# An intra-chunk decay tree whose score levels are joined two by two, on tiles of 32 keys

### What is the reference?

```python
h = rmsnorm(x, norm1_g); proj = einsum('btd,de->bte', h, w_in)      # 1024 tokens, 1024 -> 6144
# pool_in, pool_gate, q, f_logit, i_in, rec_gate: 1024 columns each
y_pool = causal_multiscale_pool(pool_in, ...) * silu(pool_gate)      # windows 2, 4, 8, 16
f = lb + (1 - lb) * sigmoid(f_logit)
q, k, v, G = silu(q), 1 - f, i_in, cumsum(log(f))                    # 8 heads of 128
A[t, s] = sum_d q[t, d] * k[s, d] * exp(G[t, d] - G[s, d])           # s <= t
o = A v + (q exp(G)) S
y_rec = (rmsnorm(o) * rec_norm_g) * silu(rec_gate)
out = rmsnorm(x + concat(y_pool, y_rec) @ w_out, final_norm_g)
```

### What does the change do?

Sizes 2 and 4, and 8 and 16, are one step each, so seven steps stand where nine stood. In a joined step K is scaled only up to m, and three sets of queries meet it: the m level's, the 2m level's for the later half of the keys' block, and the 2m level's times one more block total for the earlier half. The sets are written to `moved` (over `FS[0]` and half of `FS[1]`), two by ScalarE and one by VectorE, in a new step `slots` just behind the tree step before. Each head then has four products of 32 keys under 48 queries, each to its own 32 partitions of `T1`. VectorE's masked copy of a joined step is twelve copies of 32 partitions. Levels 32 and 64 load only the 32 or 64 keys used (16 products and 8), and level 64's copy has no mask. `state 1 1` moves ahead of `level 0`.

```diff
+TILE = 32
+MERGED = (2, 8)
+MERGED_AT = 3
+ALONE = {2: 1, 5: 32, 6: 64}
...
-    + own("rg", 0, 1) + [("level", 0), ("state", 1, 1), ("V", 1, 2, 0, 4), ("level", 1), ("pairs", 1), ("V", 1, 2, 4, 8), ("level", 2)]
-    + own("rg", 2, 3, 4) + [("state", 1, 2), ("tok", 5), ("V", 1, 3, 0, 4), ("level", 3), ("V", 1, 3, 4, 8)]
-    + own("rg", 5) + [("level", 4)] + own("rg", 6, 7) + [("rgout",), ("state", 1, 3), ("V", 1, 4, 0, 4), ("level", 5), ("V", 1, 4, 4, 8)]
-    + out(0, 1, 2) + [("state", 1, 4), ("level", 6), ("V", 1, 5, 0, 4), ("level", 7), ("V", 1, 5, 4, 8)]
-    + out(3, 4, 5) + [("state", 1, 5), ("level", 8), ("V", 1, 6, 0, 6), ("read", 0), ("V", 1, 6, 6, 8)]
+    + own("rg", 0, 1) + [("state", 1, 1), ("level", 0), ("V", 1, 2, 0, 4), ("level", 1), ("pairs", 1), ("V", 1, 2, 4, 8), ("level", 2), ("slots", 0)]
+    + own("rg", 2, 3, 4) + [("state", 1, 2), ("tok", 5), ("V", 1, 3, 0, 4), ("level", 3), ("slots", 1), ("V", 1, 3, 4, 8)]
+    + own("rg", 5, 6, 7) + [("rgout",), ("state", 1, 3), ("V", 1, 4, 0, 4), ("level", 4), ("V", 1, 4, 4, 8)]
+    + out(0, 1, 2) + [("state", 1, 4), ("V", 1, 5, 0, 4), ("level", 5), ("V", 1, 5, 4, 8)]
+    + out(3, 4, 5) + [("state", 1, 5), ("level", 6), ("V", 1, 6, 0, 6), ("read", 0), ("V", 1, 6, 6, 8)]
...
+            def slots(i):
+                m = MERGED[i]
+                act.wait_ge(tree, merged_base(i))
+                act.wait_ge(*((lvl_done, MERGED_AT + i) if i else (kq_low, 2)))
+                act.activation(slot(0, m), slot_queries(m), ACT.Copy).then_inc(slot_a, 1)
+                act.wait_ge(tree, merged_base(i) + 1)
+                act.activation(slot(1, 2 * m), slot_queries(2 * m), ACT.Copy).then_inc(slot_b, 1)
+
...
+            def queries_up(m):
+                dve.tensor_tensor(pair_half(Q[:], m, 0), pair_half(Q[:], m, 0), pair_total(m, 1).to_broadcast([P, D // (2 * m), m]),
+                                  ALU.mult).then_inc(tree, 1)
+
+            def keys_up(m):
+                dve.tensor_tensor(pair_half(K, m, 1), pair_half(K, m, 1), pair_total(m, 0).to_broadcast([P, D // (2 * m), m]),
+                                  ALU.mult).then_inc(tree, 1)
+
+            def slots(i):
+                m, base = MERGED[i], merged_base(i)
+                dve.wait_ge(tree, base)
+                dve.wait_ge(slot_a, i + 1)
+                queries_up(m)
+                total_up(m)
+                dve.wait_ge(tree, base + 2)
+                if i:
+                    dve.wait_ge(lvl_done, MERGED_AT + i)
+                later = TOT[m].rearrange("p (b n four) -> p b n four", b=HEADS * (P // TILE), four=4)[:, :, :, 2:3]
+                dve.tensor_tensor(slot(2, 2 * m), slot_queries(2 * m), later.to_broadcast(list(slot(2, 2 * m).shape)), ALU.mult).then_inc(slot_c, 1)
+                dve.wait_ge(slot_b, i + 1)
+                dve.wait_ge(slot_c, i + 1)
+                queries_up(2 * m)
+
+            def merged_scores(i):
+                m, base = MERGED[i], merged_base(i)
+                scores = T1[:, 0:HEADS * SLOTS].rearrange("p (h s c) -> p s h c", h=HEADS, s=3)
+                for s, (size, row) in enumerate(((m, LEVELS.index(m)), (2 * m, LEVELS.index(2 * m)), (2 * m, len(LEVELS) + i))):
+                    into = AT.rearrange("p (h n two m) -> p h n two m", h=HEADS, two=2, m=size)[:, :, :, 0, :]
+                    if s:
+                        dve.wait_ge(at_part, (3 * (P // TILE) - 1) * i + (P // TILE) * s)
+                    for j in range(P // TILE):
+                        rows, per = slice(j * TILE, (j + 1) * TILE), TILE // (2 * size)
+                        dst = into[rows, :, j * per:(j + 1) * per, :]
+                        mask = masks[rows, row:row + 1, j * (TILE // 2):(j + 1) * (TILE // 2)].rearrange("p a (n m) -> p a n m", m=size)
+                        done = at_ready if (s, j) == (2, P // TILE - 1) else at_part
+                        dve.copy_predicated(dst, mask.bitcast(u32).to_broadcast(list(dst.shape)),
+                                            scores[rows, s].rearrange("p h (n m) -> p h n m", m=size)).then_inc(done, 1)
+                dve.wait_ge(tree, base + 3)
+                keys_up(m)
+                dve.wait_ge(tree, base + 4)
+                keys_up(2 * m)
+                total_up(2 * m)
+
...
+                if 2 * m == P:
+                    dve.tensor_copy(dst[m:P], T1[m:P].rearrange("p (h n m) -> p h n m", h=HEADS, m=m)).then_inc(at_ready, 1)
+                else:
+                    dve.copy_predicated(dst, mask.bitcast(u32).to_broadcast(list(dst.shape)),
+                                        T1.rearrange("p (h n m) -> p h n m", h=HEADS, m=m)).then_inc(at_ready, 1)
...
+                elif j not in ALONE:
+                    i = j - MERGED_AT
+                    for ready in (slot_a, slot_b, slot_c):
+                        pe.wait_ge(ready, i + 1)
+                    for h in range(HEADS):
+                        for b in range(P // TILE):
+                            c = (h * (P // TILE) + b) * SLOTS
+                            mm = pe.matmul(T1[b * TILE:(b + 1) * TILE, h * SLOTS:(h + 1) * SLOTS], K[:, h * P + b * TILE:h * P + (b + 1) * TILE],
+                                           moved[:, c:c + SLOTS], start=True, stop=True)
                 else:
-                    m = LEVELS[j - 2]
-                    pe.wait_ge(tree, 1 + 3 * (j - 2))
+                    m = ALONE[j]
+                    pe.wait_ge(tree, 1 + 3 * LEVELS.index(m))
                     for h in range(HEADS):
-                        q = pair_half(Q[:, h * P:(h + 1) * P], m, 0)
-                        mm = pe.matmul(T1[:, h * P // 2:(h + 1) * P // 2], K[:, h * P:(h + 1) * P], q, start=True, stop=True)
+                        if m >= TILE:
+                            for n in range(P // (2 * m)):
+                                c, keys = h * P + 2 * n * m, slice(2 * n * m + m, 2 * (n + 1) * m)
+                                mm = pe.matmul(T1[keys, h * P // 2 + n * m:h * P // 2 + (n + 1) * m], K[:, c + m:c + 2 * m], Q[:, c:c + m],
+                                               start=True, stop=True)
+                        else:
+                            q = pair_half(Q[:, h * P:(h + 1) * P], m, 0)
+                            mm = pe.matmul(T1[:, h * P // 2:(h + 1) * P // 2], K[:, h * P:(h + 1) * P], q, start=True, stop=True)
```

More of the change, by code:

```diff
@@ L15 @@
 FIRST = 3
+TILE = 32
+MERGED = (2, 8)
+MERGED_AT = 3
+ALONE = {2: 1, 5: 32, 6: 64}
+LEVEL_STEPS = 7
 RING = 3
@@ L146, in build_program @@
         m_lo = sb("m_lo", [P, KT * P], f32r)
-        FS = [sb(f"FS{i}", [P, T]) for i in range(3)]
+        FS_all = sb("FS", [P, 3 * T])
+        FS = [FS_all[:, i * T:(i + 1) * T] for i in range(3)]
         kT = sb("kT", [P, GROUP, PRE])
@@ L158, in build_program @@
         ident = sb("ident", [P, P])
-        masks = sb("masks", [P, len(LEVELS), P // 2])
+        masks = sb("masks", [P, len(LEVELS) + len(MERGED), P // 2])
         rcount = sb("rcount", [P, len(WINDOWS), HALO])
@@ L190, in build_program @@
         KQ = (FS[1][:], FS[0][:, 0:HALF])
+        SLOTS = 3 * (TILE // 2)
+        moved = FS_all[:, 0:HEADS * (P // TILE) * SLOTS]
         ones = region[:, 0:P]
@@ L229, in build_program @@
         onesr_ready, kq_ready, kq_high, kq_low = sem("onesr_ready"), sem("kq_ready"), sem("kq_high"), sem("kq_low")
+        slot_a, slot_b, slot_c, at_part = sem("slot_a"), sem("slot_b"), sem("slot_c"), sem("at_part")
         at_zero, k_ready, tree = sem("at_zero"), sem("k_ready"), sem("tree")
@@ L282, in pair_half, with slot, slot_queries, merged_base @@
             return b.rearrange("p (n two m) -> p n two m", two=2, m=m)[:, :, which, :]
+        def slot(i, m):
+            return moved.rearrange("p (b s n m) -> p s b n m", b=HEADS * (P // TILE), s=3, m=m)[:, i]
+        def slot_queries(m):
+            return Q[:].rearrange("p (b n two m) -> p b n two m", b=HEADS * (P // TILE), two=2, m=m)[:, :, :, 0, :]
+        def merged_base(i):
+            return 4 + 6 * i
         def pair_slots(t, j):
@@ L331, in _ @@
                 if unit == OUT[7]:
-                    sp.wait_ge(kq_low, 2)
+                    sp.wait_ge(lvl_done, MERGED_AT + len(MERGED))
                     load_late(0)
@@ L509, in _ @@
                     pairs_high(args[0])
+                elif kind == "slots":
+                    slots(args[0])
                 elif kind == "diff":
@@ L717, in tree_count, with total_up @@
                 return 1 + 3 * level
+            def total_up(m):
+                tot = TOT[m].rearrange("p (n two) -> p n two", two=2)
+                dve.tensor_tensor(TOT[2 * m], tot[:, :, 0], tot[:, :, 1], ALU.mult).then_inc(tree, 1)
+            def queries_up(m):
[4 more added lines that the diff above has]
+                                  ALU.mult).then_inc(tree, 1)
@@ L730, in level @@
                     return
-                lvl = j - 2
-                m = LEVELS[lvl]
+                if j not in ALONE:
```

(27 more changed lines are left out.)

### Where does the old version spend its time?

How to read it: one execution, slowest core, us unless ns; L and a number is a source line. 1 busy time by engine, 2 the same in 40 slices (tenths; PEclk the granted TensorE clock), 3 DMA queues, 4 the chain that set the end, 5 groups by cost and what they waited for, 6 DMA issues and landing times. The chain is left out here.

```text
span 299.7 us, 3824 instructions; the slowest of 8 cores (296.9 to 299.7 us)
## 1 busy us (share of the span) xinstructions
PE 293.0 (98%) x1512; PEld 250.1 (83%) x1512; DVE 203.2 (68%) x235; ACT 134.6 (45%) x162; POOL 1.3 (0%) x7
## 2 busy tenths in 40 slices
PE   8999999999999999999999999999999999999992
PEld 8888888888888889889888888887888889888881
DVE  0799759977997466387274568599775956533692
ACT  3997546222436336436374422345142440504582
POOL 0000000000000000001000000000000000000000
PEclk9989999999999999999999999999999999999998
DMA  6994545132026563364653522262742519680101
GB/s 161 295 324 143 186 126 146 71 139 73 0 84 185 153 203 113 106 213 141 209 176 119 197 71 70 81 169 103 212 126 85 163 49 267 232 273 27 46 0 70
DMA packets 13985, 42.00 MB, mean 140 GB/s; under 512 B 1552, under 2 KB 4368, under 8 KB 13968
## 3 DMA queue, kind: packets, MB, share of 16 engines
q1 hardware_dynamic: 13680, 41.24, 44.6%
q10 hardware_dynamic: 288, 0.52, 0.6%
HBM read 41.23 MB, written 0.52 MB: 139 GB/s over the span
## 5 line engine op out<-in xcount | busy, mean ns | idle before, releaser
L563 DVE TENSOR_TENSOR w_lo<-w_raw,w_hi 128x1024 fp32r<-128x1024 f32 x51 | 61.9, 1223 | 47.6 <-ACT w_hi L380 46.4
L380 ACT ACTIVATE w_hi<-w_raw 128x1024 fp32r<-128x1024 f32 x51 | 53.9, 1058 | 40.9 <-DMA w_raw<-w_units 10.5
L924 PE MATMUL BW<-v_hi,h_hi 128*128 128x512 f32 x128 | 51.8, 404 | 0.0
L924 PE MATMUL BW<-v_lo,h_hi 128*128 128x512 f32 x128 | 50.0, 391 | 0.0
L924 PE MATMUL BW<-v_hi,h_lo 128*128 128x512 f32 x128 | 49.9, 390 | 0.0
L435 ACT ACTIVATE v_pre<-BW,rin 128x512 f32<-128x512 f32 x14 | 9.7, 691 | 55.7 <-PE BW L924 55.7
L924 PEld LDWEIGHTS BW<-v_lo,h_hi 128*128 128x128 f32 x128 | 24.0, 188 | 5.3
L924 PEld LDWEIGHTS BW<-v_hi,h_lo 128*128 128x128 f32 x128 | 24.1, 189 | 4.4
L924 PEld LDWEIGHTS BW<-v_hi,h_hi 128*128 128x128 f32 x128 | 24.1, 188 | 4.3
L416 ACT ACTIVATE FS<-FS 128x1024 f32<-128x1024 f32 x8 | 8.5, 1062 | 19.6 <-DVE FS L614 19.5
L624 DVE TENSOR_TENSOR_SCAN FS<-FS,zero 128x896 f32<-128x896 f32 x8 | 16.2, 2021 | 0.3
(11 more groups left out here) (202 smaller groups left out, 548.7 us busy)
## 6 DMA issues: line engine op xcount, KB each, us to landing
w_raw<-w_units SPq DMA_DIRECT2D x59, 512.0 KB, 4.3
rinB<-gains SPq DMA_DIRECT2D x3, 512.0 KB, 5.7
kT<-w_units SPq DMA_DIRECT2D x3, 512.0 KB, 5.8
w_raw<-w_first SPq DMA_DIRECT2D x7, 192.0 KB, 10.3
kT<-x_t SPq DMA_DIRECT2D x2, 512.0 KB, 8.1
v_own<-x_t SPq DMA_DIRECT2D x1, 512.0 KB, 10.1
S<-x_t SPq DMA_DIRECT2D x1, 512.0 KB, 10.2
Q<-x_t SPq DMA_DIRECT2D x1, 512.0 KB, 11.2
```

The costliest lines, as they stand in the source:

```text
L380: act.activation(like_raw(split_target(unit, w_hi, v_hi), n), raw(n), ACT.Copy).then_inc(hi_ready, 1)
L563: dve.tensor_tensor(like_raw(split_target(unit, w_lo, v_lo), n), raw(n), like_raw(split_target(unit, w_hi, v_hi), n).bitcast(f32), ALU.sub ...
L924: mm = pe.matmul(BW[:, t % 2 * HALF:(t % 2 + 1) * HALF], x[:, k, tile], w[:, cols], start=(k == 0 and i == 0), stop=(k == KT - 1 and i == ...
```

### How long did it take before?

| | |
|---|---|
| median of 3 runs | 301.99 us (301.51 to 302.06) |
| profiled execution | 301.57 us, its span 299.7 us (cores 296.9 to 299.7) |
| TensorE busy | 293.0 us, 98% of the span |
| VectorE busy | 203.2 us, 68% |
| ScalarE busy | 134.6 us, 45% |
| granted TensorE clock, core 7 (slowest) | 0.989 |
| TensorE's whole waiting, by releaser | 1.1 us at the start, 0.3 us before L1064 (on `h_lo`, L712) |
| level products, L1070 | x96 records, 11.4 us, 223.6 to 263.1 us of the span |
| masked copies of the levels, L736 | x7, 6.3 us |

### What happened to the run time?

The kernel now needs 0.82% more time.

The changed kernel takes 304.92 us (median of 12 runs), the kernel before 301.85 us (12 runs beside them). The ratio is 1.0082, 95% interval 1.0064 to 1.0101: slower by 0.8%, some 2.5 us. One disturbed run of 332.5 us moves the median but not the ratio, which leaves such runs out. The profiled execution took 305.93 us; its cores span 295.8 to 302.3 us where before they spanned 296.9 to 299.7, so the slowest core lost 2.6 us, while cores 5 and 6 became 1.9 and 1.8 us shorter.

The account below looks back on a forecast made before the run. The prediction took TensorE to bound the kernel: about 2.9 us less from products and 0.3 us from the earlier wait, against 2.4 us of new wait, net about 0.8 us less, 301.1 us, range 298.8 to 303.8.

Parts of the forecast that it names:

- That TensorE bounds the kernel: In the stretch of the tree TensorE waits for nothing, so time moves by its shrunken work and any new wait.
- The price of a narrow product: Tree products on TensorE: 42 ns a record in joined steps; with levels 32 and 64, about 2.9 us less.
- The wait ahead of the first joined step: Between steps 2 and 3, new slots work of some 3.3 us against 0.9 us slack: TensorE starts about 2.4 us late.
- "It shouldn't wait" further on: Next joined step: 10 us of projections ahead of it cover some 8 us of VectorE work, so no wait.
- The rival named, at 304.4 us: Tree products: issue paces them at 60 ns a record, TensorE saves nothing, the wait stays; slower was given 0.28.
- The other rival, 299.3 us: Tree products: the four column tiles overlap down to 27 ns, giving about 299.3 us; no separate chance given.

### Why was the prediction wrong, step by step?

**The outcome and its main cause.** 301.1 us was forecast, with a range to 303.8 us; measured were 304.92 us, a ratio of 1.0082. The change saves 6.9 us of matmul time and gives back more, because it lengthens VectorE's serial work in the tree. That makes TensorE wait at three places: ahead of the first joined step, ahead of a state product, and ahead of the readout. On the slowest core these waits are 5.9 us, and the lower clock behind them takes 3.2 us more. The largest loss is ahead of the readout, up to 3.1 us on the slowest core and 1.6 us more at the lower clock: VectorE's copy of level 64 stood in its queue behind splits of weights that landed late. With that step alone moved ahead of the splits the kernel took 299.02 us, 0.9946 of the kernel before; the same move in the kernel before did nothing (1.0011). With that move, with the joined steps 2.8 us of TensorE work later, and with 9 of the 12 masked copies of each joined step left out it took 293.79 us (0.9761), with no wait left in the tree.

**That TensorE bounds the kernel: right before, not after.** It waited 0.3 us in the tree before. After the change its busy time fell by 3.8 us (6.9 us of products less, 3.2 us more at the lower clock), and its waits in the tree and the readout grew to 5.9 us on the slowest core.

**The price of a narrow product: right in direction, mis-sized.** It was put at 42 ns a record for 32 weight columns under 48 moving ones; it was 12.7 ns. Narrow products were taken one behind the other, each as long as its moving columns in proportion. At 12.7 ns they must overlap, as a quarter of the 107 ns load alone would be 27 ns; that it is the four different groups of 32 output partitions that let them is inferred from the sizes side by side (four groups 12.7 ns, two groups 20 ns, 64 columns always in the same 64 partitions 67 ns) and not tested alone. Level 32 took 0.63 us, not 1.1. Level 64 took 1.07 us, not 0.9. Together 6.9 us were saved, not 2.9. The Trainium skill, "TensorE: Matmul & The Clock Gate", section LDWEIGHTS (loading the stationary operand), gives a load time in proportion to the weight columns, 1/1.2 ns each. For 128 columns, 107 ns, the trace before agrees; for tiles of 32 in turn the 12.7 ns lie under 27 ns, an estimate by that rule for one load of 32 columns, and the measurement decides.

**The wait ahead of the first joined step: right, but not all of its cost.** 2.4 us were forecast from VectorE's order of work, 2.45 us were measured. What was left out is the clock: behind the idle time the granted clock fell to 0.5 on the slowest core and 1.6 us more were lost. On core 6 the same 2.45 us idle brought no fall, so the cost differs by core. The time varies from run to run too, 302.7 to 305.9 us in eleven of the twelve, and in each of these the slowest core had a lower mean granted clock (0.976 to 0.985) than the fastest (0.989 to 0.994).

**"It shouldn't wait" further on: the step that failed.** The forecast looked at whether the second joined step would wait (it did not) and put every other wait behind the first joined step at nothing. The twelve copies of 32 partitions take 4.47 us and 3.93 us, so VectorE's work behind the first joined step is 9.2 us and not 8. Already ahead of the second joined step TensorE waits 0.3 to 1.9 us for a state product's input, which ScalarE copies out of PSUM only behind its copies of the queries, and these wait for VectorE; with 9 of 12 copies left out, or with the joined steps later, that wait is gone. VectorE then runs behind with the weight splits, the loads that they free go out 3 us late (249.85 us in place of 246.82), and all that stands behind those splits in VectorE's order is late: the level 64 copy began at 266.8 us for scores that were ready at 260.8. Leaving out 9 of 12 copies sent the first of those loads out at 245.53 us and brought the kernel to 299.61 us (0.9965). It left 0.7 to 1.6 us of the readout's wait on four cores, and there the splits still waited for their loads (3.0 us on the slowest core), so the loads' own time to land is the rest; one of them took 11.8 us in the changed kernel. The Trainium skill, "TensorEngine Tiling (Array Packing)", section PSUM Bottleneck, warns that tiling speeds up TensorE but not the copies out of PSUM; the case agrees and goes further: 10.3 us of products became 3.3, while the copies of levels 2 and 4 grew from 2.0 us to 4.5.

**The rival named, at 304.4 us,** was that issue paces small products at 60 ns a record, so that the tree costs TensorE no less. It comes near the time measured, but by a cause that isn't there: the records came 12.7 ns apart, and it was the waits, bigger than forecast, and the clock behind them that cost. The other rival, 299.3 us if narrow products overlap down to 27 ns, had the products nearer and the same waits missing.

**Removing the first wait alone would not have helped.** With the joined steps 2.8 us of work later on TensorE, that wait was gone and the kernel took 303.6 us (1.0096): 1.5 us came back ahead of level 32 and 3.7 to 6.4 us ahead of the readout.

### What carries over to other kernels?

When a change makes the bounding engine's work shorter by giving another engine more of it, follow that engine's queue from the change to the next place where anything waits for it, weight splits and buffer releases included, not to the next use alone. A short operation that the critical path needs should not stand in an in-order queue behind work that waits for a transfer nobody needs yet; moving one such step was worth 4.1 us here. Price a TensorE wait with what the clock takes behind it: 2.45 us idle cost 4.1 us in all on one core and 2.45 on another. A change whose waits alone (5.9 us on the slowest core) are less than its saving (7.2 us) can still come out slower by the clock (3.2 us there).

### What did the runs show of the hardware that was not expected?

- Fp32 products of 32 weight columns, sent in turn to four groups of 32 output partitions, cost 12.7 ns a record, against 107 ns for 128 weight columns; 32 columns in two groups (level 32) cost 20 ns, and 64 columns always in the same 64 partitions (level 64) 67 ns.
- A masked copy of 32 partitions by 128 elements takes 281 to 444 ns (median 300), so the four that cover 128 partitions by 128 elements take some 1.2 us, more than one copy of 128 partitions by 512 elements (0.70 us for level 4).
- Behind the same 2.45 us of idle time the lower clock set in within 0.2 us of TensorE's first new record on core 2 and 1.4 us after it on core 7, stayed for some 3.3 us on both, and did not come at all on core 6.
